# C tiles of a hybrid decoder layer projected from two column groups in place of three

## What was changed

`GB4` and `GE2` are replaced with one group of 324 adjacent columns of region K: the 4 last columns of one group, 62 columns that the C tile doesn't use, and the 258 of before. One bank takes them. `take_x` reads the bank twice: once past the first 66 columns, once the first 4. The second read is counted on `s_taken`, so the waits on that semaphore now count it too.

```diff
           group("K", E0, N_E, NEAR0, 2, 4), group("K", O0, N_O, FIRST_OWN, 2, 5),
-          group("K", B0 + FAR - 4, 4, 4 * FAR - 13, 4, 2), group("K", E0 + 62, N_O, NEAR0 + 124, 2, 5))
+          group("K", E0 - 4, N_E + 4, NEAR0 + 124, 2, 5))
 GROUPS_X = GROUPS[:6]
-GO, GB4, GE2 = 5, 6, 7
+GO, GC = 5, 6
+C_SKIP = 4 + 62
...
-            units += [dict(s=s, kind="x", m=KT + 2 + i, c=1, g=g, n=GROUPS[g]["n"]) for g in (GB4, GE2, GO)]
+            units += [dict(s=s, kind="x", m=KT + 2 + i, c=1, g=g, n=GROUPS[g]["n"]) for g in (GC, GO)]
...
+    extras_to = lambda u: sum(1 for w in x_no if w <= u and units[w]["g"] in (GO, GC))
...
-                if units[u]["g"] == GO:
-                    engine.wait_ge(s_taken, sum(1 for w in x_no if w <= u and units[w]["g"] == GO))
+                if units[u]["g"] in (GO, GC):
+                    engine.wait_ge(s_taken, extras_to(u))
...
-                act.wait_ge(s_taken, t + 1)
+                act.wait_ge(s_taken, extras_to(x_last[m]))
...
-                own = OWN if unit["g"] == GO else unit["n"]
+                skip = C_SKIP if unit["g"] == GC else 0
+                own = OWN if unit["g"] == GO else unit["n"] - skip
...
-                dve.tensor_tensor(with_axes(xc_in[:, 0:1], [[group["step"], own]], TAPS - 1 + group["first"]), bank_at[u][:, 0:own],
-                                  rstd[:, at:at + own], ALU.mult).then_inc(x_taken, 1)
+                dve.tensor_tensor(with_axes(xc_in[:, 0:1], [[group["step"], own]], TAPS - 1 + group["first"]), bank_at[u][:, skip:skip + own],
+                                  rstd[:, at + skip:at + skip + own], ALU.mult).then_inc(x_taken, 1)
+                if unit["g"] == GC:
+                    dve.tensor_tensor(with_axes(xc_in[:, 0:1], [[4, 4]], TAPS - 1 + 4 * FAR - 13), bank_at[u][:, 0:4],
+                                      rstd[:, at:at + 4], ALU.mult).then_inc(s_taken, 1)
...
-                dve.wait_ge(s_taken, t + 1)
+                dve.wait_ge(s_taken, extras_to(x_last[m]))
```

More of the change, by code:

```diff
@@ L74 @@
           group("K", E0, N_E, NEAR0, 2, 4), group("K", O0, N_O, FIRST_OWN, 2, 5),
-          group("K", B0 + FAR - 4, 4, 4 * FAR - 13, 4, 2), group("K", E0 + 62, N_O, NEAR0 + 124, 2, 5))
+          group("K", E0 - 4, N_E + 4, NEAR0 + 124, 2, 5))
 GROUPS_X = GROUPS[:6]
-GO, GB4, GE2 = 5, 6, 7
+GO, GC = 5, 6
+C_SKIP = 4 + 62
+assert GROUPS[GC]["n"] - C_SKIP == N_O
 C_FIRST = FIRST_OWN - 1
```

## The computation

```python
h = _rmsnorm(x, norm_w)
proj = h @ w_in
q, k, v, g, z, xbc, dt_raw = jnp.split(proj, cuts, axis=-1)
...
y = conv_b + sum(xpad[:, i:i + t] * conv_w[i] for i in range(CONV_W))
return jax.nn.silu(y)
...
xs = xc[..., :D_SSD]...
bm = xc[..., D_SSD:D_SSD + gn]...
cm = xc[..., D_SSD + gn:]...
```

## The kernel as it stood

| | before |
|---|---|
| median of 3 runs | 965.68 us (964.96 to 977.75) |
| the profiled execution | 969.98 us, span 968.2 us (core 4) |
| spans of the cores | 954.4 to 968.2 us |
| PE busy | 882.3 us (91%), 7027 matmuls |
| DVE busy | 570.0 us (59%) |
| ACT busy | 372.4 us (38%) |
| chain that ended last | PE 59%, DVE 9%, issue 7%, DMA 6% |

### Its profile

One profiled execution on the slowest core, in us unless ns is written; L12 is line 12 of the kernel. 1 busy time (PEld: TensorE's weight loads), 2 busy tenths in 40 slices (PEclk: granted clock), 3 DMA queues, 4 the chain that ended last, 5 costly groups with the idle time before them and its releaser, 6 DMA issues.

```text
span 968.2 us, 18026 instructions; the slowest of 8 cores (954.4 to 968.2 us)
## 1 busy us (share of the span) xinstructions
PE 882.3 (91%) x7027; PEld 848.2 (88%) x7027; DVE 570.0 (59%) x1217; ACT 372.4 (38%) x648; POOL 176.7 (18%) x190
## 2 busy tenths in 40 slices
PE   2889799899999999979979899989998999978997
PEld 0668799899999999979969898989998999978997
DVE  2696855746764676653434455554576564658743
ACT  4762531512341243343423344333444344453521
POOL 0064000000000000013331331412333232321000
PEclk9999999899999999989999999998999999997989
DMA  7911342521323132440683205149343322393521
GB/s 158 256 45 19 106 81 49 138 55 36 90 77 88 53 84 55 82 109 28 200 21 91 88 29 155 49 72 100 99 94 100 87 69 72 102 290 102 190 88 45
DMA packets 59493, 90.76 MB, mean 94 GB/s; under 512 B 9888, under 2 KB 51408, under 8 KB 55426
## 3 DMA queue, kind: packets, MB, share of 16 engines
q1 hardware_dynamic: 54698, 85.89, 36.4%
q10 hardware_dynamic: 4712, 3.72, 1.4%
HBM read 79.88 MB, written 18.65 MB: 102 GB/s over the span
## 4 chain that ended last, share of the span: by engine, by line
PE 59%; DVE 9%; issue 7%; DMA 6%; SPq 4%; ACT 3%; POOL 1%; another core or an unknown queue 0%; ACTq 0%; DVEq 0%; POOLq 0%
PE bank L1203 41%; SPq L506 3%; PE y_bank L1317 3%; DMA p_cexp<-cum 3%; PE tiny L1371 3%; DMA p_K_lo_raw<-ysT 2%; DVE p_xc L1563 2%; PE k_turn L1250 2%; ACT p_w_hi L767 2%; PE tiny L1294 1%; PE sums L1294 1%; PE bank L1259 1%; PE bank L1260 1%; DVE p_w_lo L1499 1%; PE k_turn L1436 1%
## 5 line engine op out<-in xcount | busy, mean ns | idle before, releaser
L1203 PE MATMUL bank<-p_K_hi,p_w_hi 128*128 128x258 f32 (+5 forms) x720 | 225.3, 313 | 8.9 <-DVE p_K_lo L1516 7.3
L1203 PE MATMUL bank<-p_K_lo,p_w_hi 128*128 128x258 f32 (+5 forms) x720 | 220.3, 306 | 0.0
L1203 PE MATMUL bank<-p_w_hi,p_K_hi 128*128 128x256 f32 (+1 forms) x704 | 205.5, 292 | 1.3 <-issue 1.3
L1203 PE MATMUL bank<-p_K_hi,p_w_lo 128*128 128x258 f32 (+6 forms) x672 | 205.5, 306 | 0.0
L1203 PE MATMUL bank<-p_w_hi,p_K_lo 128*128 128x256 f32 (+1 forms) x704 | 200.1, 284 | 2.7 <-issue 2.7
L1203 PE MATMUL bank<-p_w_lo,p_K_hi 128*128 128x256 f32 (+1 forms) x704 | 200.1, 284 | 0.1
L1203 PEld LDWEIGHTS bank<-p_K_hi,p_w_hi 128*128 128x128 f32 (+1 forms) x720 | 137.9, 192 | 13.7 <-issue 11.3
L1203 PEld LDWEIGHTS bank<-p_K_lo,p_w_hi 128*128 128x128 f32 (+1 forms) x720 | 138.1, 192 | 2.4 <-issue 1.2
L1203 PEld LDWEIGHTS bank<-p_w_hi,p_K_hi 128*128 128x128 f32 (+1 forms) x704 | 132.3, 188 | 3.4 <-issue 3.4
L1203 PEld LDWEIGHTS bank<-p_w_hi,p_K_lo 128*128 128x128 f32 (+1 forms) x704 | 132.4, 188 | 1.1 <-issue 1.1
L1203 PEld LDWEIGHTS bank<-p_w_lo,p_K_hi 128*128 128x128 f32 (+1 forms) x704 | 132.5, 188 | 0.7 <-issue 0.7
(11 more groups left out here) (281 smaller groups left out, 1590.9 us busy)
## 6 DMA issues: line engine op xcount, KB each, us to landing
p_w_lo_raw<-w_slabs SPq DMA_DIRECT2D x31, 1024.0 KB, 7.0
p_table<-bias SPq DMA_DIRECT2D x16, 545.5 KB, 5.4
p_K_lo_raw<-xT SPq DMA_DIRECT2D x3, 1536.0 KB, 22.6
bias<-rows SPq DMA_DIRECT2D x8, 384.0 KB
p_K_hi_raw<-w_slabs SPq DMA_DIRECT2D x3, 1024.0 KB, 7.2
p_F_lo_raw<-xT SPq DMA_DIRECT2D x2, 1408.0 KB, 21.2
bias<-rows SPq DMA_DIRECT2D x8, 321.0 KB
p_table<-bias SPq DMA_DIRECT2D x16, 160.0 KB, 5.9
```

The costliest lines, as they stand in the source:

```text
L1203: last = pe.matmul(out, left, right, start=k == 0 and i == 0, stop=k == KT - 1 and i == 2)
```

## Measured

The kernel needs nearly the same time, 0.43% more.

Timed side by side, 22 runs each, the kernel before took 969.87 us and the changed one 973.02 us (medians). The ratio of the changed kernel to the one before is 1.0043, with a 95% interval of 1.0024 to 1.0062, so the change costs about 4.2 us (2.3 to 6.0). The profiled execution of the changed kernel took 977.11 us.

A forecast was written before the change was run, and what follows sets the result against it. The prediction took the distance between TensorE's matmul starts to count where C tiles are made. 2.0 us from the second tile and 1.0 from the first, 3.0 off 965.7 us, gave 962.7 us, range 959.5 to 966.0 us.

The forecast's parts named there:

- The matmuls saved: TensorE, C tiles: the merged unit takes 3.5 us in place of 5.5, sparing 2.0 us per tile, 4.0 us in all.
- The second tile's 2.0 us come off the end: Second C tile, where TensorE does not stop: its saved 2.0 us should shorten the whole time.
- The banks, the weights and the DMA don't change: Whole kernel: banks, weights and DMA were said to stay as before; no time was given for this.
- TensorE's stops grow by at most what the first tile saves, and half of its 2.0 us is kept: Stops behind the first C tile may grow by its saving; one more z unit ahead keeps about 1.0 us.
- The way to the other side: VectorE: first C tile's convolution ahead of dt chain work delays `p_xend` by 2 to 4 us; end at about 967 us.

## Looking back

### Why the prediction was wrong

The prediction was 962.7 us, 3.0 us under the kernel before. The change made it 0.43% slower, about 4.2 us.

**The main cause.** The order of SyncE's DMA queue changed. SyncE issues the spreads, bulk copies of the attention's bias table that are wanted much later, at units of even number. One unit less in the first C tile moves all later numbers by one, and five spreads in place of four come ahead of the first load of `p_cexp`. VectorE's first product for the first x tile (`p_seg`) waits for that load, and TensorE waits for VectorE. This `p_seg` started 71.9 us after the store of the dt values was issued in place of 67.2, and the eighth x tile's was still 3.7 us late (medians over 8 cores). With the spreads moved to odd numbers in the changed kernel, four lay ahead of the load again, and it ran at 0.9927 of the kernel before (0.9888 to 0.9965) in place of 1.0043. With the same edit in the kernel before, five lay ahead, and it ran at 1.0154 (1.0076 to 1.0232). The edit also moves all later spreads, so neither ratio is the price of the fifth spread alone. Two forms of the changed kernel that differ only in it took 957.17 and 969.29 us, and 8.0 of these 12.1 us were there at the first `p_seg`.

**The matmuls saved: right.** A matmul of 4 columns was said to cost nearly what one of 258 costs, and the merge to save 2.0 us per tile. After, matmuls of 324 columns start 0.149 us apart, so the two merged units take 3.6 us in place of 5.5. The forecast had 0.147 us for these starts: it read 0.145 us from two matmuls of 320 columns, where a stretch of 14 of them gives 0.149. The Trainium skill, "TensorE: Matmul & The Clock Gate", section "LDWEIGHTS (loading the stationary operand)", puts a weight load at columns / 1.2 ns, an estimate of 107 ns for 128 columns; by that rule, the weight load fills the 0.11 us between matmuls of 4 columns. The trace agrees in size; no run here changed the weight loads. That the 3.9 us come off the time isn't resolved: with a third unit of a single matmul kept in each C tile, so that all numbers of units stay, the kernel ran at 0.9991 of the time before (0.9946 to 1.0036), which holds both no gain and the 3.0 us forecast.

**The second tile's 2.0 us come off the end: borne out in place.** From the `p_seg` of the fourth x tile to that of the fifth, the stretch with the second C tile, each core's time went from 72.6 to 70.9 us (medians over 8 cores).

**"The banks, the weights and the DMA don't change": this step failed.** The transfers stayed the same in number and size, but not in order. The prediction saw that everything placed by units moves one place, and followed it on TensorE and VectorE only. SyncE's program is placed by the same numbers, and by whether a number is even. The first load of `p_cexp` was asked for 54.1 us after the store of the dt values was issued in place of 51.1 (medians over 8 cores). The page of the kernel before had the queue in sight: in its chain that ended last, SyncE's line L506, the issue of the spreads, stands with 3% and the DMA `p_cexp<-cum` with another 3%.

**TensorE's stops grow by at most what the first tile saves, and half of its 2.0 us is kept: this fell with it.** It took the landing of the DMA as fixed and only TensorE's arrival as moving. The copies of B's transposes did as said: the wait for them went from 4.1 to 5.9 us, nearly all of the 2 us saved. But the waits on VectorE's first work behind the late loads grew too. In all, TensorE's waits from 85 to 230 us grew by 6.8 us (12.6 to 19.4, median over 8 cores). From 230 to 500 us they grew by 1.2 us more, and behind that they fell by 0.6 us. 6.8 + 1.2 - 0.6 less the 3.9 us of matmuls saved is 3.5 us, inside the 2.3 to 6.0 us measured. This sum is a rough one: the median of the eight spans in the same two executions grew by 0.4 us only, that of the slowest core by 6.5. With SyncE's order around the first x tile put back in the changed kernel, the waits from 85 to 230 us were 13.5 us, 0.9 above those of the kernel before, near the 1.0 us that the forecast gave them; the two were profiled in separate sets of runs.

**The way to the other side: the right side by another mechanism.** The forecast's way to a slower kernel, at about 967 us, had the convolution of the first C tile delay `p_xend` by 2 to 4 us on VectorE. `p_xend` was late, but with VectorE's order left as the change made it and only SyncE's put back, the kernel took 957.17 us against 962.87 us for the kernel before.

**What the first theory behind the result had wrong.** It blamed the store of the chunk ends, which VectorE also waits for. But the most striking line of the trace after, a 1 KB store that landed after 16.7 us in place of 5.1, isn't the cause. With that store moved ahead alone it landed in 2.8 to 4.9 us and the kernel still took 1.0084 of the time before. On the way to the end it was covered by the later load of `p_cexp`.

**What stays open.** With the spreads at odd numbers the changed kernel gains 7 us, more than the 3.9 us of matmuls, though the interval (3.4 to 10.8 us) holds both. Odd numbers also change the order at and behind the second C tile. The traces show what goes with it: from the fourth to the fifth `p_seg` the changed kernel took 65.4 us with odd numbers and 70.2 to 70.9 us with even ones, while the kernel before took 72.6 to 73.0 us with either. From the fifth to the eighth every kernel with odd numbers took about 88 us and every one with even numbers about 85. So the kernel before loses some 3 us with odd numbers there and gains nothing at the second C tile, which is part of why the order costs it 15 us and the changed kernel less. No run took these later stretches apart from the first load, so their cause isn't shown.

### What to carry to other kernels

Where one numbered list of work units places the work of all engines, taking a unit out is also a change of the DMA order. Before predicting, write down the DMA queue around the change as it was and as it will be, above all where it is placed by an even or odd number, and ask which load someone waits for and how many bulk transfers now lie ahead of it. After the result, test the longest new wait before believing it: here the load that landed last, and not the one whose wait grew most, set the time.

### What was not expected of the hardware

Issuing a DMA is not always short for the engine that issues it. On core 4 SyncE's median issue of a table spread took 0.75 us before and 0.59 us after, but the longest took 9.6 us before and 11.2 us after, three in a row 14.94 us, and the `p_cexp` load behind them 7.2 us to issue. In the kernel before it landed 16.8 us after its issue began. The Trainium skill, "DMA: Bandwidth & Descriptors", section "Issuing engines are not separate DMA queues", calls the issuing sequencer's time usually small beside the DMA; here the measurement differs, 7.2 of the 16.8 us were issue. One spread more or less ahead of the first `p_cexp` load moved the first `p_seg` by 8.0 us (72.3 against 64.3, medians over 8 cores of two forms of the changed kernel on one chip that differ only in whether the spreads stand at even or odd units).

A small store also waits behind bulk in the same queue: 1 KB landed after 13.2 us (median over 8 cores) with a 1 MB weight slab and a spread issued just ahead of it, after 8.1 us with the slab alone, and after 4.9 us with neither. The same page, section "Queues, rings and completion order", says that each DMA engine takes the descriptors of a ring in order; the landings agree with that. How much of the delay is the order and how much the shared bandwidth, no run here separates; on core 4 of the changed kernel 4.73 of the 16.7 us were the issue itself.
